# Modulation units spread over three key tiles, and gain rows formed from broadcast columns on TensorE

**Profile.** The page is one execution under the profiler, slowest core; times in us unless marked ns, Lnnn a source line. Parts: engine busy times, 40 slices in busy tenths (PEclk is TensorE's granted clock), DMA queues, the critical chain, the costliest instruction groups (busy, mean ns, idle before and its releaser), DMA issues.

```text
span 574.5 us, 7285 instructions; the slowest of 8 cores (568.9 to 574.5 us)
## 1 busy us (share of the span) xinstructions
PE 527.8 (92%) x2598; PEld 416.9 (73%) x2598; DVE 415.6 (72%) x553; ACT 307.8 (54%) x465; POOL 94.8 (17%) x85
## 2 busy tenths in 40 slices
PE   3989999999949999899999899999898989999985
PEld 0179888668848999898877678886587767777664
DVE  1178945586856477268979737749997888999994
ACT  4187628712011010067877854327577688877772
POOL 1000000000000008600000000009500003666630
PEclk9999999999968999899999999999999989999999
DMA  8997631394890456999999998335999959999900
GB/s 248 304 298 255 184 110 74 94 318 144 291 289 3 163 166 209 327 335 340 313 334 341 315 337 294 113 110 144 276 285 340 341 171 305 339 333 332 314 7 37
DMA packets 37843, 136.89 MB, mean 238 GB/s; under 512 B 4208, under 2 KB 4592, under 8 KB 37680
## 3 DMA queue, kind: packets, MB, share of 16 engines
q1 hardware_dynamic: 37440, 134.59, 72.5%
q0 software_dynamic: 368, 1.84, 0.9%
HBM read 135.89 MB, written 0.52 MB: 237 GB/s over the span
## 4 chain that ended last, share of the span: by engine, by line
PE 53%; DVE 24%; DMA 14%; ACT 4%; issue 4%; DVEq 0%; SPq 0%; ACTq 0%
DVE w_lo L985 13%; PE ps L1458 12%; PE ps L1460 12%; PE ps L1459 12%; PE ps L1637 6%; DMA raw<-w_ada_a 4%; DMA late<-w_gb 4%; DMA late<-w_g 3%; PE ps L1556 3%; PE ps L1478 2%; DVE ada_acc L973 2%; PE ps L1493 2%; DVE u_y L1429 2%; ACT w_hi L570 2%; DVE u_y L1431 2%
## 5 line engine op out<-in xcount | busy, mean ns | idle before, releaser
L985 DVE TENSOR_TENSOR w_lo<-late,w_hi 128x1024 fp32r<-128x1024 f32 x92 | 124.0, 1376 | 35.3 <-ACT w_hi L570 35.0
L570 ACT ACTIVATE w_hi<-late 128x1024 fp32r<-128x1024 f32 x92 | 96.1, 1057 | 61.7 <-DMA late<-w_cb 30.5
L985 DVE TENSOR_TENSOR w_lo<-raw,w_hi 128x1024 fp32r<-128x1024 f32 x55 | 73.0, 1341 | 13.2 <-ACT w_hi L570 13.0
L570 ACT ACTIVATE w_hi<-raw 128x1024 fp32r<-128x1024 f32 x55 | 57.9, 1058 | 38.4 <-DMA raw<-w_k 27.7
L973 DVE SCALAR_TENSOR_TENSOR ada_acc<-raw,silu_c,ada_acc 128x1024 f32<-128x1024 f32 x28 | 36.0, 1286 | 6.2 <-DVE ada_acc L973 5.1
L523 POOL TENSOR_TENSOR z_lo<-z_sum,z_hi 128x512 fp32r<-128x512 f32 x7 | 11.8, 1721 | 146.4 <-ACT z_hi L810 146.3
L1458 PE MATMUL ps<-w_hi,hz_hi 128*128 128x512 f32 x80 | 32.3, 404 | 3.3 <-DVE w_lo L985 3.2
L1458 PE MATMUL ps<-hx_hi,w_hi 128*128 128x256 f32 (+1 forms) x96 | 33.1, 345 | 1.2 <-DVE hx_lo L1005 1.2
L1458 PE MATMUL ps<-a_hi,w_hi 128*128 128x512 f32 x80 | 31.7, 396 | 1.0 <-ACT z_sum L807 0.9
L1458 PE MATMUL ps<-w_hi,h_hi 128*128 128x512 f32 x66 | 30.5, 463 | 1.2 <-DVE h_lo L1404 1.2
L1459 PE MATMUL ps<-a_lo,w_hi 128*128 128x512 f32 x80 | 31.6, 395 | 0.0
(11 more groups left out here) (269 smaller groups left out, 1293.3 us busy)
## 6 DMA issues: line engine op xcount, KB each, us to landing
raw<-w_ada_b SPq DMA_DIRECT2D x32, 512.0 KB, 6.2
late<-w_up SPq DMA_DIRECT2D x26, 512.0 KB, 9.2
raw<-w_up SPq DMA_DIRECT2D x18, 512.0 KB, 9.3
raw<-w_ada_a SPq DMA_DIRECT2D x16, 512.0 KB, 11.2
late<-w_dn SPq DMA_DIRECT2D x16, 512.0 KB, 10.2
tok<-tokens SPq DMA_DIRECT2D x10, 512.0 KB, 11.0
late<-w_g SPq DMA_DIRECT2D x10, 512.0 KB, 19.7
late<-w_v SPq DMA_DIRECT2D x10, 512.0 KB, 19.2
```

The lines of the kernel that those rows point to most:

```text
L570: act.activation(w_hi[SLOT[s]][:, :], raw[HOME[r]][:, :], ACT.Copy).then_inc(hi_done, 1)
L985: dve.tensor_tensor(lo[:, :], src[:, :], hi[:, :].bitcast(F32), ALU.subtract).then_inc(raw_used, 1)
```

**Starting point.**

| what | value |
|---|---|
| time, median of 3 runs (lowest, highest) | 577.0 us (575.39, 577.51) |
| profiled execution: its time, span of the slowest core | 576.51 us, 574.5 us |
| spans of the 8 cores | 568.9 to 574.5 us |
| busy: TensorE, VectorE, ScalarE, GpSimd | 92%, 72%, 54%, 17% |
| granted TensorE clock, mean of core 0 | 0.978 |
| moved by the transfers | 136.89 MB, mean 238 GB/s |
| scores of head 1, third chunk: wait of TensorE for VectorE | 8.1 us |
| diag products on GpSimd, 4 of 128x1024 | 398.35 to 409.74 us, 2.88 us each |
| gain rows on TensorE, 8 matmuls of 512 columns | 435.39 to 437.41 us |
| chunks of key tile 6: X, Y (512 columns, 24 matmuls each) and Z (258 columns) | about 5.5 us and 2.9 us at the full clock |

**Computes.**

```python
mod = (silu(c) @ w_ada + b_ada).reshape(6, D)          # D = 1024, w_ada is [1024, 6144]
h = rms_norm(x, g_pre) * (1 + mod[1]) + mod[0]         # own tokens, all tokens, context
q, k, v, g, conv parts, gates = h @ w_in               # keys for 1024 + 256 tokens
o = retention(rotary(q), rotary(k), v, decays)         # 4 heads, dk 256, dv 512
y = (sig(ga) * conv_branch @ w_conv_out
     + sig(gb) * (silu(g) * norm(o)) @ w_ret_out) @ w_o
x = x + mod[2] * rms_norm(y, g_post)                   # "norm row" gain_y = mod[2] * g_post
h = rms_norm(x, g_ffn) * (1 + mod[4]) + mod[3]
f = conv_ffn(h, w_up, w_down)                          # FF = 2816
x = x + mod[5] * rms_norm(f, g_ffn_post)               # "norm row" gain_f = mod[5] * g_ffn_post
```

**Change tried.** The 24 ada units stand as 5, 7 and 12 behind kb+1, kb+2 and kb+3. ScalarE makes the high parts of kb+2 and kb+3 two chunks sooner in its program (before chunks 19 and 22, not 21 and 24). On VectorE three ada units stand behind the scores of head 1, and five behind unit kb+3. On TensorE the modulation columns of block 0 move behind chunk 22. The diag tiles and the splits of the gains are gone: a gain column, broadcast to 128 columns, is the stationary operand of an fp32 matmul with the identity, 8 matmuls of 128 columns for a row. The first row is made where both were made; the second is made in the wait behind the output projection, in place of 6 filler matmuls of 512 columns, and copied by ScalarE behind the high parts of the FFN input.

```diff
-for _n, _count in ((1, 16), (3, 8)):
+for _n, _count in ((1, 5), (2, 7), (3, 12)):
     ADA_AFTER[U["kb"] + _n] = _count
...
# GpSimd
-            pool.wait_ge(gain_ok, 6)
-            pool.wait_ge(w_done, U["xn"] + NALL)
-            pool.wait_ge(z_sh, 2 * KT)
-            for n in range(2):
-                for part, out in ((gain_hi, diag_hi[n]), (gain_lo, diag_lo[n])):
-                    pool.tensor_tensor(out[:, :, :], ident[:, :].unsqueeze(1).broadcast_to([P, KT, P]),
-                                       part[:, n, :].bitcast(F32).unsqueeze(2).broadcast_to([P, KT, P]), ALU.mult).then_inc(dg_ok, 1)
...
# ScalarE
-                if j in (21, 24):
-                    hi_through(U["kb"] + 2 + j // 24)
+                if j in (19, 22):
+                    hi_through(U["kb"] + 2 + j // 22)
...
             def head_roots(blk):
+                act.wait_ge(z_lo_ok_p, KT - 1)
...
-                    for n in range(2):
-                        act.wait_ge(row_mm, n + 1)
-                        act.activation(gain_row[n][:, :], pair(3 - n), ACT.Copy).then_inc(row_ok, 1)
+                    act.wait_ge(row_mm, 1)
+                    act.activation(gain_row[0][:, :], pair(3), ACT.Copy).then_inc(row_ok, 1)
...
             for n in range(1, 4):
                 pair_hi(n)
+            act.wait_ge(row_mm, 2)
+            act.activation(gain_row[1][:, :], pair(1), ACT.Copy).then_inc(row_ok, 1)
...
# VectorE
             lo_through(U["kb"] + 2)
             decay_scores(1)
+            raw_through(RAW_OF[U["kb"] + 2] + 3)
             key_modulation(0)
             rotate(2, 0)
             rotate(2, 1)
             lo_through(U["kb"] + 3)
-            raw_through(RAW_OF[U["kb"] + 3] + 3)
+            raw_through(RAW_OF[U["kb"] + 3] + 5)
             decay_scores(2)
             key_modulation(1)
-            raw_through(RAW_OF[U["kb"] + 3] + 7)
+            raw_through(RAW_OF[U["kb"] + 3] + 10)
...
-            raw_through(RAW_OF[U["kb"] + 3] + 8)
+            raw_through(RAW_OF[U["kb"] + 3] + 12)
...
-                    for n, g in enumerate((gain_y, gain_f)):
-                        dve.wait_ge(gain_ok, 2 + 2 * n)
-                        dve.tensor_scalar(gain_hi[:, n, :], g[:, :], 1.0, None, ALU.mult).then_inc(gain_ok, 1)
-                        dve.wait_ge(gain_ok, 3 + 2 * n)
-                        dve.tensor_tensor(gain_lo[:, n, :], g[:, :], gain_hi[:, n, :].bitcast(F32), ALU.subtract).then_inc(gain_ok, 1)
...
# TensorE
             scores(1)
+            keys(22)
             key_modulation(0)
-            for j in range(22, 26):
+            for j in range(23, 26):
                 keys(j)
...
-            for n in range(2):
-                pe.wait_ge(dg_ok, 2 * n + 2)
-                for r in range(2):
-                    for part in (diag_hi[n], diag_lo[n]):
-                        done = pe.matmul(ps[:, 6 - 2 * n + r, :], ones_r[:, :], part[:, 4 * r:4 * r + 4, :].rearrange("p k t -> p (k t)"),
-                                         start=(part is diag_hi[n]), stop=(part is diag_lo[n]))
+            def gain_rows(gain, bank):
+
+                for k in range(KT):
+                    done = pe.matmul(ps[:, bank + k // 4, k % 4 * P:(k % 4 + 1) * P], gain[:, k:k + 1].broadcast_to([P, P]), ident[:, :],
+                                     start=True, stop=True)
                 done.then_inc(row_mm, 1)
+
+            pe.wait_ge(gain_ok, 2)
+            gain_rows(gain_y, 6)
             tail("ro", heads_split, 0)
...
             keep_clock(8)
             pe.wait_ge(y_dve, 5)
-            keep_clock(6)
+            gain_rows(gain_f, 2)
...
+            pe.wait_ge(row_ok, 2)
             for k in range(FT - TAIL):
```

More of the change, by code:

```diff
@@ L266, in build @@
     gain_f = sb("gain_f", [P, KT], after())
[L267 to L270, removed]
+    mask_row = sb("mask_row", [P, HALO], after())
     dec = sb("dec", [P, 8, 8], after())
@@ L350, in build @@
     x1 = sb("x1", [P, D], AT + 16 * kb)
-    diag_hi = [sb(f"diag_hi{n}", [P, KT, P], KR + 4 * kb * n, F32R) for n in range(2)]
-    diag_lo = [sb(f"diag_lo{n}", [P, KT, P], KR + 4 * kb * (2 + n), F32R) for n in range(2)]
     m_n = sb("m_n", [P, D], HX + 16 * kb)
@@ L403, in build @@
     ones_ok = sem("ones_ok")
-    gain_ok, dg_ok, row_mm, row_ok = sems("gain_ok dg_ok row_mm row_ok")
+    gain_ok, row_mm, row_ok = sems("gain_ok row_mm row_ok")
     o_sq, o_rt, o_inv, og_ok, og_t, og_hi_ok, og_lo_ok = sems("o_sq o_rt o_inv og_ok og_t og_hi_ok og_lo_ok")
@@ L1369, in _ @@
                 lo_through(min(AHEAD[U["wo"] + i], U["up"] + LOOK - 2))
-            dve.wait_ge(row_ok, 2)
+            dve.wait_ge(row_ok, 1)
             def mean_bias(first, bias, done):
@@ L1747, in merged_transposes @@
                 pe.wait_ge(mg_ok, n + 1)
-                pe.wait_ge(row_ok, 2)
+                pe.wait_ge(row_ok, 1)
                 for j in range(4):
```

**After the run.** Faster: a run takes 0.9% less time than it did.

The changed kernel takes 571.8 us (median of 4 runs, 571.7 to 572.6) against 577.25 us for the kernel before on the same chip (4 runs, 575.4 to 578.8). The ratio is 0.991, with a 95% interval of 0.988 to 0.994: faster by 5.5 us, inside the range of the prediction, 2.3 us short of its centre. Some executions of every kernel are slow ones, in which the cores of one die show a lower clock; all times and ratios here compare the others, and only the profile of the kernel with the rows alone is of a slow one, whose cores 0 and 1 lose their time behind the stretches of the table (117.2 us there, where the other cores take 105.7).

The account below looks back on a forecast made before the run. The prediction took the transfer order to bound the key stage, and low parts slowed beside GpSimd's diag products to feed TensorE in the value stage. 4 + 3 + 1 - 0.5 = 7.5 us off 577.0 gave 569.5 us, range 564.5 to 574.5.

Parts of the forecast that it names:

- the 3.5 us forecast (3 + 1 - 0.5): Value stage and rows: low parts without GpSimd 3 us, narrower row products 1 us, less 0.5 us for ScalarE's copy.
- TensorE's wait of 8.1 us in the scores of head 1: Key stage: TensorE stands 8.1 us behind kb+2; this and the slow stretch go, idle and clock together costing about 13 us.
- The new waits: Key stage: moved ada units on VectorE give waits of about 2, 4 and 1.5 us at modulation columns, chunk 25, head 2.
- The 4 us for the key stage: Key stage ends some 5 us sooner at a full clock, or 4 us with small dips, and that is kept.
- small dips: Key stage: lower TensorE clock, making the gain 4 us instead of some 5 us at a full clock.
- four slowed low parts: Value stage: four low parts lose about 1.7 us each without GpSimd; TensorE has some 3 us to win.
- 1 us for "narrower" row products: Row products: the narrower form saves about 1 us.
- ScalarE's copy of the second row: Ahead of the FFN's high parts: the copy may cost 0.5 us.
- the terms 4, 3, 1 and -0.5 us: Key stage 4 us, value-stage low parts 3 us, row products 1 us, ScalarE's copy -0.5 us; sum 7.5 us.

Follow-up runs that it names:

- the kernel with the rows alone: Rows from broadcast columns and no diag products on GpSimd, key stage as before, against the kernel before: 573.5 us, ratio 0.996.
- the key-stage part alone: Ada units, high parts and chunk 22 moved, diag products and both row products as before, against the kernel before: 573.6 us, ratio 0.995.
- the next kernel: The changed kernel with three ada units moved ahead of the scores of head 1 on VectorE: ratio 0.984 to the kernel before.

**Why the forecast held, and which of its terms did not.**

The forecast was 569.5 us with a range of 564.5 to 574.5 us; the kernel takes 571.8 us against 577.25 us, ratio 0.991 (0.988 to 0.994). The change has two parts that do not touch each other. With the key-stage part alone the ratio was 0.995 (0.992 to 0.997), 3.0 us for the 4 us forecast; with the row part alone, which takes in the value stage, it was 0.996 (0.993 to 0.999), 2.2 us for the 3.5 us forecast (3 + 1 - 0.5). The two intervals, 1.5 to 4.6 us and 0.7 to 3.9 us, hold the forecasts, so what was off in a term is read from the stretches of the profiles. Their product is the ratio of both together.

**The main cause in the key stage: weight unit kb+2 no longer waits behind 16 modulation units.** The prediction said that TensorE's wait of 8.1 us in the scores of head 1 was the transfer order's doing, and that it would go. It went. The low part of kb+2 was begun at 164.8 us before (core 0) and is begun at 150.9 us after (core 5, which is 4 us later than core 0 was when the stage begins), and VectorE then stands idle for 9 us. TensorE now waits 1.8, 1.7 and 0.7 us on the slowest core (4.2 us in all), and the stretch from the scores of head 0 to the convolution products is 71.6 us, not 76.9 us, in the median of the cores. Nothing was given back behind it: with this part alone the later stretches were 118.1, 62.8 and 64.0 us, against 118.3, 62.9 and 63.9 us before. The kernel with ScalarE's high parts back at their old places kept a stretch of 71.6 us, so another measure in this stage, the high parts two chunks sooner, is worth nothing here. A further one, the modulation columns behind chunk 22, was not taken out alone.

**The new waits stand where the prediction put them, but are shorter.** It forecast waits of about 2, 4 and 1.5 us at the modulation columns, at chunk 25 and in the scores of head 2. They measure 1.8, 1.7 to 2.5 and up to 0.9 us. That the second is shorter because TensorE comes to it later, partly at the lower clock, fits the next kernel, where TensorE comes sooner and waits longer, but was not tested by itself. With three modulation units moved into the 9 us in which VectorE had stood idle, the first and the third went, the one at chunk 25 became 3.9 us, and the ratio to the kernel before fell to 0.984 (0.981 to 0.987). So VectorE's queue, not the transfers, bounds this stretch now.

**The 4 us for the key stage, with "small dips" of the clock, came out of two terms that were both off.** The waits were taken as 7.5 us and are 4 to 5 us; the dips were taken as 1 us (5 us at a full clock, 4 us with dips) and cost 1.6 to 5.0 us, by core. Before, one long wait hit all cores alike: the first stretch took 76.2 to 77.5 us on every core. After, all cores lose something to the lower clock, but not the same. What the granted clock takes is worked out from its share below 1.00 in the windows from 130 to 170, 170 to 190 and 190 to 208 us. It takes from cores 0, 2, 3 and 6 some 1.6 to 1.8 us, and their stretch is 71.2 to 71.4 us; from cores 1 and 7 it takes 3.4 us (72.7 and 71.8 us); from cores 4 and 5 it takes 5.0 us (74.3 and 73.9 us). Core 4, where the three clocks give 0.03 x 40 + 0.02 x 20 + 0.19 x 18 = 5.0 us:

```profile
130.00:170.00 40.00, 37.25 (x232) 33.23 (x230) 20.99 (x27) 7.38 (x16) 0.00 (x0) 0.97 0.47 154
170.00:190.00 20.00, 17.05 (x105) 14.87 (x104) 17.43 (x20) 1.98 (x5) 0.00 (x0) 0.98 0.64 207
190.00:208.00 18.00, 18.00 (x81) 15.32 (x81) 12.50 (x13) 1.53 (x3) 0.00 (x0) 0.81 0.75 237
```

A slow stretch that one core has and another has not looks like this in the windows of core 4 and of core 2 in the same execution:

```profile
190.00:200.00 10.00, 10.00 (x40) 8.33 (x40) 7.01 (x7) 0.00 (x0) 0.00 (x0) 0.66 0.80 232
```

```profile
190.00:200.00 10.00, 10.00 (x56) 8.73 (x57) 7.00 (x8) 0.69 (x1) 0.00 (x0) 1.00 0.92 288
```

Core 4 has 40 matmuls in the 10 us at a mean clock of 0.66, core 2 has 56 at the full clock, with the same program and nearly the same waits (1.8, 2.2 and 0.7 us against 1.8, 2.3 and 0.9 us). In the timeline of core 5 matmuls of 512 columns follow each other every 0.43 us at 198 us, and every 0.23 us at 184 us: the levels of 1.2 and 2.4 GHz. With the three units in the gap, where two of the three waits are gone, no core's clock is below 1.00 from 130 to 170 us, though the modulation columns are still made there; only the wait before them is gone. Behind the wait of 3.9 us that this kernel keeps, seven cores show 0.91 and one 0.83 from 170 to 190 us, and the stretch is 69.8 us on seven cores and 71.0 us on that one. So the uneven dips come and go with the waits; why one core dips for longer than its neighbour is not shown.

How much of this reaches the time, which is that of the slowest core, is less clear. In the profiled pair the median core fell by 7.9 us, the time by 5.5 us. But that pair flatters the change: over the 16 executions of the kernel before whose core spans are known the median core is at 572.0 us on average (570.3 to 573.6; the profiled one is the highest), and over the four of the changed kernel at 565.7 us, 6.3 us less. The slowest core lies 2.8 us above the median core before and 4.3 us after, and the spans lie 3.0 to 9.6 us apart before and 7.9 to 9.7 us after; with the key-stage part alone it is 4.0 us and 4.2 to 11.7 us. That the spread has grown is likely, then, but four executions do not settle it. A part of the spread is older than this stage: in the profiled execution after the scores of head 0 begin at 129.9 to 135.3 us, and the slowest core is the one that begins last.

**The main cause in the value stage: VectorE and GpSimd slow each other.** The prediction took 3 us, as low parts of 2.9 us would fall to 1.2 us. They did, and the stretch that holds the value stage fell from 63.9 to 60.6 us. The changed kernel with four unused products put back on GpSimd had low parts of 2.9 us again, waits of TensorE of 3.2 us (0.8 us without them) and a stretch of 63.8 us; its time, from two executions, does not show the 3 us (571.9 us). In the trace before, the low parts beside the products start every 2.84 us, and so do the products: read together, each operation of one engine waits for one of the other. The Trainium skill, on the page "SBUF — State Buffer", section "SBUF: two separate sides", says that the ports which the two engines share are an exclusive lock, held for a whole instruction, and that a VectorE operation with two inputs in SBUF takes part against a GpSimd operation that reads SBUF. This case's traces agree: the low parts have both inputs in SBUF and took 2.91 us beside the products, while the scaled head outputs, with one input in PSUM, took 1.41 us for two in both traces. The prediction counted four slowed low parts; three were, as the fourth stands beside the z_lo parts, which stay (2.31 us before and after).

**A term that was wrong: 1 us for "narrower" row products.** The prediction compared eight matmuls of 512 columns with eight of 128 and took them for cheaper. The profile shows each fp32 product as two instructions, and the row takes as long as two rows did:

```profile
431.67 1.95 PE L1752 MATMUL ps<-ident,gain_y 128*128 128x128 f32 x16
```

That is 1.95 us for one row against 2.02 us (435.39 to 437.41 us) for both before, so the saving was nothing, not 1 us. The fp32r products of 512 columns cost 0.23 us each; the fp32 products of 128 columns cost 0.24 us each. The Trainium skill, on the page "FP8 and Floating Point Precision", section "TensorE Precision Notes", puts a true fp32 product at 4 passes through the array; four times 128 columns is the 512 of the other form, and the trace agrees with that.

**A term that was right in place and too small: ScalarE's copy of the second row.** Taken as 0.5 us, it cost 0.9 us: the copy lasts 1.02 us and stands ahead of the first high parts of the FFN. With the copy moved to the middle of the FFN the stretch went from 13.0 back to 12.1 us in the median of the cores. On cores whose clock dips there it is 13.0 to 13.1 us with the copy or without it.

Put together for the median core of the profiled pair: 5.3 + 3.3 - 0.9 = 7.7 us, and the median span fell by 7.9 us (573.6 to 565.7 us). That this lies so close to the forecast 7.5 us is luck in part: against the terms 4, 3, 1 and -0.5 us the stretches gave 1.3 and 0.3 us more and 1.0 and 0.4 us less. The time fell by 5.5 us; the other 2.2 us are what the slowest core loses and what this pair flatters, and the runs do not part the two.

**What to carry to other kernels.**

A transfer queue that is served in order sets when a weight arrives: a unit that TensorE needs soon must not stand behind units that another engine takes at leisure. When such work is moved, lay the queue of that engine beside the consumer's and look for its idle time, as three units moved into a gap of 9 us were worth some 3.7 us here (0.984 against 0.991, the first from two executions), against 3.0 us for the whole key-stage part of the change. Small waits matter twice: behind waits of about 2 us the cores lost another 1.6 to 5.0 us to the lower clock, unevenly, and the slowest core is the time. And before work is given to GpSimd, look at what VectorE does beside it.

**What the runs showed of the hardware that was not expected.**

A row formed by eight fp32 products of 128 columns costs TensorE 1.95 us, as much as eight fp32r products of 512 columns (2.02 us). And waits of 0.7 to 2.5 us, much shorter than the 8.1 us before, were followed by stretches at the lower clock on every core, but of unequal length (mean clock 0.66 over 10 us on core 4, 1.00 on core 2 in the same window).
